# Down phases of a two-layer encoder: six sums of tiles that lie on the chip go from adding transfers to VectorE, and the weights' adding transfers are issued in another order

## The chip, the cores and the metric

The kernel runs on one core of one Trainium2 chip. The metric is the device time of one launch in microseconds (us). All arithmetic that counts is float32; a float32 product is built on TensorE (PE) from a high part and a low part of each factor, so that one product takes three matmuls (high by high, high by low, low by high).

## The reference

Two layers of a streaming encoder for 512 + 64 = 576 token columns, width 1024, hidden width 2816. Each layer has a gated feed-forward block before and one after the token mixing:

```python
def ffn_half(x, g, wg, wu, wd):
    h = rmsnorm(x, g)
    return x + 0.5 * ((jax.nn.silu(h @ wg) * (h @ wu)) @ wd)

def layer(...):
    h = ffn_half(h, n1, w1g, w1u, w1d)
    ...                                  # z = rmsnorm(h) @ w_in, three kinds of mixing, h += m @ w_out
    h = ffn_half(h, n2, w2g, w2u, w2d)
```

The change touches the product with `wd`, called the down phase here. There are four of them (two layers, two feed-forward blocks).

## The kernel before

Activations lie transposed: features on the 128 partitions, tokens along the free axis. A down phase multiplies the 1024 x 2816 matrix `wd` (transposed) by the 2816 x 576 matrix `hidden`. It does so in Winograd's form of Strassen's algorithm: both factors are cut in quarters (tokens into EARLY and LATE halves of 288, hidden rows into two halves of 11 tiles of 128, output columns into two halves of 512), and seven products of quarters or of sums of quarters take the place of eight.

**Stages, groups, units.** The seven products are the stages M2, M1, M7, M6, M5, M3, M4, in this order. A stage has three groups n (4, 4 and 3 tiles of hidden rows; n runs from 0 to 20 over the phase), a group has two units u (two of the four output tiles each). One unit of a 4-tile group is 24 matmuls of 128x128 by 128x288. For each unit ScalarE (ACT) copies the weights to `w_high` (`unit_high`, L1224), VectorE (DVE) subtracts to make `w_low` (`unit_low`, L2125). The units use a ring of four buffers. For each group ACT and DVE do the same for the hidden rows (`part_high` L1215, `part_low` L2119, tile `down_operand`). VectorE and ScalarE run their lists in program order; a wait holds everything behind it.

**Where the sums come from.** Sums of weight quarters are made by transfers: `wz` (tile `down_block`) is loaded once for M1, and then receives three adding transfers, one quarter after the other, for M7, M6 and M3. Each is issued by GpSimd (POOL) with `accum_op=add`, three groups each, and each must wait until the units of the group before it in the same place have been split. The weights of M5 (groups 12, 13, 14; tile `down_weights`) are loaded by SyncE (SP) and then receive one adding transfer each (`wd_added`). So a phase has 12 adding transfers of weights. All transfers that POOL issues are in one queue (software_dynamic, q0), all that SP issues in another (hardware_dynamic, q1); both run on the same 16 DMA engines.

**Sums of hidden rows** (`part_sum`, L2099 to L2107) are made by VectorE, except the fourth, T4 (for stage M4), which is three adding transfers `hidden<-hidden`. **Sums of products**: ACT copies finished products from PSUM (`keep_product`, L1234) into `acc11`, `acc_u`, `acc22`, `acc21` (tiles `down_c`, `down_u`); adding transfers `down_c<-down_u` make acc11, acc21 and acc22 out of them; VectorE scales them (`scale_sums`, L2138), and another adding transfer each (`h<-down_c`) puts them on the residual vectors `h`. `pair_sum` and `pair_out` (L2132 to L2152) are VectorE's sums of `down_u` with PSUM.

**POOL's list in a down phase** is `down` in the gpsimd block (L1008 is the adding transfer of weights, L1012 the adding transfer from tile to tile). SP's list is `down` in the sync block (L786, L801).

**After a down phase** comes the mixing (phases 0 and 2), whose first weights are split by ACT (`high`, L1078) and POOL (`low`, L965), or the next layer's gate and up products, or the end.

## Time and profile before

| | |
|---|---|
| median of 3 runs | 2064.92 us (2062.72 to 2065.92) |
| the profiled execution | 2065.86 us, of which the program's span is 2064.1 us |
| PE busy | 1991.1 us, 96% of the span |
| DVE busy | 1653.6 us, 80% |
| ACT busy | 1042.5 us, 51% |
| POOL busy | 460.9 us, 22% |
| software_dynamic queue | 66.79 MB, 18.2% of 16 engines over the span |

Busy time is the union of an engine's instructions; register, branch, semaphore and transfer-issuing instructions do not count. The profile names for each instruction how long its engine was idle before it and what released it. The first down phase runs from 271.9 us to about 408.4 us of the span; the other three begin near 893.4, 1281.6 and 1904.5 us.

### The profile page before, as it was taken

To read this page: it belongs to the slowest core of one execution; us is meant where nothing else is said; L and a number is where in the kernel's file an instruction comes from. 1 tells how busy PE (TensorE), PEld (TensorE's weight loads), DVE (VectorE), ACT (ScalarE), POOL (GpSimd) and SP (SyncE) were. 2 spreads that over 40 slices of the span, in tenths; PEclk is the share of its full clock that TensorE was granted. 3 is DMA by queue.
4 is the path that set the end of the run, shared out by engine and by line. 5 is a ranking of instruction groups with operands and counts; after the bars stand their busy time and mean duration, and the time that the engine had idled before them with its cause. 6 is when DMAs were issued, how large, how long until landed. Compare 5 with 4: busy or idle time off the path is not lost. (4 is left out here: it accounts for less than half of the span.)

```text
span 2064.1 us, 39923 instructions
## 1 busy us (share of the span) xinstructions
PE 1991.1 (96%) x14990; PEld 1933.3 (94%) x14990; DVE 1653.6 (80%) x2307; ACT 1042.5 (51%) x1787; POOL 460.9 (22%) x302
## 2 busy tenths in 40 slices
PE   9999998899999999998999999898999999999987
PEld 7999998899889999998999999898987899999987
DVE  7999985856667999985799999667567599999666
ACT  6544454564646544454564444455545464444453
POOL 1222212142112222212112221222411122221220
PEclk9999999999999999999999999999999999999998
DMA  4323389552112323279623233993321123233992
GB/s 133 103 82 101 102 231 202 117 125 66 34 54 82 99 85 102 92 232 203 146 83 102 82 101 127 255 215 81 89 58 44 62 74 99 93 101 98 269 197 73
DMA packets 223473, 242.12 MB, mean 117 GB/s; under 512 B 36096, under 2 KB 175104, under 8 KB 223360
## 3 DMA queue, kind: packets, MB, share of 16 engines
q1 hardware_dynamic: 184064, 171.68, 26.7%
q0 software_dynamic: 37184, 66.79, 18.2%
q10 hardware_dynamic: 2112, 2.10, 0.3%
q8 instruction: 77, 1.26, 0.2%
q14 instruction: 36, 0.29, 0.0%
HBM read 216.28 MB, written 3.62 MB: 107 GB/s over the span
## 5 line engine op out<-in xcount | busy, mean ns | idle before, releaser
L1644 PE MATMUL pair<-t_parts,chunk_high 128*128 128x288 f32 x4480 | 893.9, 296 | 2.3 <-issue 1.7
L1644 PEld LDWEIGHTS pair<-t_parts,chunk_high 128*128 128x128 f32 x4480 | 719.9, 189 | 4.0 <-DVE chunk_low L2209 3.7
L1644 PE MATMUL pair<-t_parts,chunk_low 128*128 128x288 f32 x2240 | 661.9, 295 | 0.0
L1780 PE MATMUL pair<-down_operand,w_high 128*128 128x288 f32 x2112 | 429.5, 299 | 37.5 <-DVE down_operand L2119 37.5
L1644 PEld LDWEIGHTS pair<-t_parts,chunk_low 128*128 128x128 f32 x2240 | 421.7, 188 | 0.0
L1130 ACT ACTIVATE chunk_high<-chunk_sum 128x512 fp32r<-128x512 f32 x320 | 199.5, 631 | 380.3 <-DVE chunk_sum L2197 184.7
L971 POOL TENSOR_TENSOR chunk_low<-set_raw,chunk_high 128x512 fp32r<-128x512 f32 x160 | 228.7, 1439 | 716.1 <-ACT chunk_high L1130 716.1
L1780 PEld LDWEIGHTS pair<-down_operand,w_high 128*128 128x128 f32 x2112 | 344.7, 191 | 39.4 <-DVE down_operand L2119 39.4
L1780 PE MATMUL pair<-down_operand,w_low 128*128 128x288 f32 x1056 | 314.7, 298 | 0.0
L2209 DVE TENSOR_TENSOR chunk_low<-chunk_sum,chunk_high 128x512 fp32r<-128x512 f32 x320 | 207.1, 689 | 7.8
L1780 PEld LDWEIGHTS pair<-down_operand,w_low 128*128 128x128 f32 x1056 | 202.2, 191 | 0.0
L965 POOL TENSOR_TENSOR w_low<-raw,w_high 128x1024 fp32r<-128x1024 f32 (+1 forms) x46 | 114.6, 2495 | 346.3 <-ACT w_high L1078 346.3
L2125 DVE TENSOR_TENSOR w_low<-down_block,w_high 128x1024 fp32r<-128x1024 f32 (+1 forms) x96 | 107.0, 1132 | 91.2 <-ACT w_high L1224 91.2
L1224 ACT ACTIVATE w_high<-down_block 128x1024 fp32r<-128x1024 f32 (+1 forms) x96 | 93.9, 982 | 109.3 <-DMA down_block<-in_w_down_dram 70.1
L1130 ACT ACTIVATE chunk_high<-set_raw 128x512 fp32r<-128x512 f32 x240 | 145.8, 620 | 0.0
L1215 ACT ACTIVATE down_operand<-hidden 128x1152 fp32r<-128x1152 f32 (+1 forms) x72 | 78.0, 1083 | 85.4 <-PE pair L1780 74.7
L2119 DVE TENSOR_TENSOR down_operand<-hidden,down_operand 128x1152 fp32r<-128x1152 f32 (+1 forms) x72 | 90.3, 1254 | 34.1 <-ACT down_operand L1215 34.1
L1593 PE MATMUL pair<-x_high,w_high 128*128 128x288 f32 x448 | 100.0, 306 | 7.3 <-POOL w_low L965 7.3
L1149 ACT ACTIVATE outputs<-outputs 128x576 f32<-128x576 f32 x88 | 59.3, 687 | 87.4 <-DVE outputs L2278 87.3
L1593 PE MATMUL pair<-x_high,w_low 128*128 128x288 f32 x448 | 97.5, 300 | 0.0
L1593 PE MATMUL pair<-x_low,w_high 128*128 128x288 f32 x448 | 97.4, 300 | 0.0
L1008 POOL DMA_DIRECT2D down_block<-in_w_down_dram x36 | 48.5, 1348 | 211.2 <-DVE w_low L2125 167.5
(297 smaller groups left out, 3398.7 us busy)
## 6 DMA issues: line engine op xcount, KB each, us to landing
set_raw<-in_w_gate_dram SPq DMA_DIRECT2D x44, 1024.0 KB, 5.3
set_raw<-in_w_up_dram SPq DMA_DIRECT2D x43, 1024.0 KB, 5.3
down_block<-in_w_down_dram POOLq DMA_DIRECT2D x24, 1024.0 KB, 11.2
down_weights<-in_w_down_dram SPq DMA_DIRECT2D x20, 1024.0 KB, 11.4
raw<-in_w_in_dram SPq DMA_DIRECT2D x20, 512.0 KB, 3.9
down_weights<-in_w_down_dram SPq DMA_DIRECT2D x12, 768.0 KB, 4.8
down_block<-in_w_down_dram POOLq DMA_DIRECT2D x12, 768.0 KB, 10.3
down_block<-in_w_down_dram SPq DMA_DIRECT2D x8, 1024.0 KB, 8.1
```

The costliest lines, as they stand in the source:

```text
L965: nc.gpsimd.tensor_tensor(**low_of(s, slot_size(s))).then_inc(low_ready, 1)
L971: nc.gpsimd.tensor_tensor(out=cl[:, j], in0=set_raw[b][:, :, int(j == A12), 0:P], in1=ch[:, j].bitcast(F32), op=ALU.subtract).then_inc(low ...
L1130: nc.scalar.activation(ch[:, j], src, ACT.Copy).then_inc(chunk_high, 1)
L1149: nc.scalar.activation(g, g, ACT.Silu).then_inc(silu_done, 1)
L1215: nc.scalar.activation(parts_of(n)[0], hid[:, tiles, cols], ACT.Copy).then_inc(x_high, 1)
L1224: nc.scalar.activation(ring_part(wh, u), src, ACT.Copy).then_inc(w_high, 1)
L1593: mm = nc.tensor.matmul(ps[p][:, half, 0:HALF], w, x[:, half * HALF:(half + 1) * HALF], start=first and k == 0 and q == 0, stop=last and k ...
L1644: mm = nc.tensor.matmul(out, c[:, j, p, :], tr[p // 2][:, seat(p), x, t, :], start=p == 0 and n == 0, stop=p == KP - 1 and n == 2)
L1780: mm = nc.tensor.matmul(out, wt, x[:, k, :], start=g == 0 and k == 0 and i == 0, stop=g == GROUPS - 1 and k == GROUP_K[g] - 1 and i == 2)
L2119: nc.vector.tensor_tensor(low, hid[:, tiles, cols], high.bitcast(F32), ALU.subtract).then_inc(x_low, 1)
L2125: nc.vector.tensor_tensor(ring_part(wl, u), src, ring_part(wh, u).bitcast(F32), ALU.subtract).then_inc(w_low, 1)
L2209: nc.vector.tensor_tensor(cl[:, j], src, ch[:, j].bitcast(F32), ALU.subtract).then_inc(low_by_dve, 1)
```

## The change

Per down phase:

- The three sums of products (c11, c21, c22) and the three groups of T4 are VectorE instructions (`more_sums`, and `part_sum` with `i >= T4_SUM`) instead of adding transfers. ACT makes six copies of products instead of eight (acc21 is written by VectorE as `acc_u + acc22`).
- Three tile-to-tile adding transfers are left, those onto `h`; they are at the end of POOL's list.
- POOL's adding transfers of weights are issued in the order M7, M6, M5 (groups 12 to 14), M3, where it was M7, M5, M6, M3.
- SP issues the loads of groups 12, 13 and 14 after the three adding transfers of M7 have landed. Group 18's load, next in SP's list, comes behind them.
- VectorE makes `w_low` of unit 38 before the first `pair_out`, not between the two.
- In phases 0 and 2 ACT splits the first two weight slots of the mixing after the 5th and 7th vector of `h`, not after the 7th and 8th.

```diff
-T3_SUM, T2_SUM, T1_SUM = 0, 3, 6
-COPIED_AT = (5, 6, 11, 12, 17, 17, 18, 18)
+T3_SUM, T2_SUM, T1_SUM, T4_SUM = 0, 3, 6, 9
+COPIED_AT = (5, 6, 11, 12, 17, 18)
@@ SP, down
-                lows_made(sp, ph, 4)
+                lows_made(sp, ph, 6)
+                for signal in wz_added:
+                    sp.wait_ge(signal, 16 * (3 * ph + 1))
                 group(12, KH, second)
-                lows_made(sp, ph, 6)
                 group(13, KH, second)
                 group(14, KH, second)
@@ POOL, down
                 add_to_block(M7, KH, second)
+                add_to_block(M6, 0, second)
                 for n in (12, 13, 14):
                     b, rows = W_BUFFER[n], GROUP_K[n % GROUPS]
                     pool.wait_ge(wd_in[b], 16 * (W_LOADS[b] * ph + W_LOAD_OF[n]))
                     add_to(wd[b][:, 0:rows, :], 4 * (n % GROUPS), rows, second, wd_added[n % GROUPS])
-                add_to_block(M6, 0, second, [0])
-                pool.wait_ge(m_copied, len(COPIED_AT) * ph + 4)
-                add_part(acc11, acc_u, c11_added)
-                add_to_block(M6, 0, second, [1, 2])
-                sums_made(pool, ph, "c11:scale")
-                add_part(h[:, 0:4, LATE], acc11, c11_added)
                 add_to_block(M3, 0, first)
-                for g in range(GROUPS):
...
-                    add_part(hid[:, rows, LATE], hid[:, KH + rows.start:KH + rows.stop, LATE], t4_added[g])
...
+                for name, dst, part, signal in (("c11", h[:, 0:4, LATE], acc11, c11_added), ("c21", h[:, 4:KD, LATE], acc21, c21_added),
+                                                ("c22", h[:, 4:KD, EARLY], acc22, c22_added)):
+                    sums_made(pool, ph, f"{name}:scale")
+                    stand_alone(pool)
+                    nc.gpsimd.dma_start(dst, part[:, :, :], accum_op=ALU.add).then_inc(signal, 16)
@@ DVE, part_sum
+                else:
+                    dve.wait_ge(x_sum, N_XSUMS * ph + T2_SUM + g + 1)
+                    ins = nc.vector.tensor_tensor(hid[:, rows, LATE], hid[:, rows, LATE], b11, ALU.add)
@@ DVE
+            def more_sums(ph, name):
+
+                if name == "c11":
+                    dve.wait_ge(m_copied, len(COPIED_AT) * ph + 4)
+                else:
+                    sums_made(dve, ph, {"c21": "u2:1", "c22": "u4:1"}[name])
+                    dve.wait_ge(m_copied, len(COPIED_AT) * (ph + 1))
+                dst, add = {"c11": (acc11, acc11), "c21": (acc21, acc22), "c22": (acc22, acc22)}[name]
+                nc.vector.tensor_tensor(dst[:, :, :], acc_u[:, :, :], add[:, :, :], ALU.add).then_inc(m_sum, 1)
@@ DVE, down
-                sums_first = {3: [T2_SUM], 4: [T2_SUM + 1], 5: [T2_SUM + 2], 6: [T1_SUM], 7: [T1_SUM + 1], 8: [T1_SUM + 2]}
+                sums_first = {3: [T2_SUM], 4: [T2_SUM + 1], 5: [T2_SUM + 2], 6: [T1_SUM], 7: [T1_SUM + 1], 8: [T1_SUM + 2],
+                              10: [T4_SUM], 11: [T4_SUM + 1], 14: [T4_SUM + 2]}
@@ DVE, down, end
+                unit_low(ph, 38)
                 pair_out(ph, 0)
-                unit_low(ph, 38)
                 pair_out(ph, 1)
@@ ACT, down_to_mixing
+                    if m == 4:
+                        high(layer, ZIN)
                     if m == 6:
-                        high(layer, ZIN)
-                    if m == 7:
                         high(layer, ZIN + 1)
```

POOL's list of one down phase before: `down_block` is the block for M7, M6 and M3, `down_weights_79` to `_81` are groups 12 to 14 of M5, the rest goes from tile to tile.

```order
19 L1008 DMA down_block<-in_w_down_dram 128x4x512 x2
20 L1008 DMA down_block<-in_w_down_dram 128x3x512
21 L1008 DMA down_weights_79<-in_w_down_dram 128x4x512
22 L1008 DMA down_weights_80<-in_w_down_dram 128x4x512
23 L1008 DMA down_weights_81<-in_w_down_dram 128x3x512
24 L1008 DMA down_block<-in_w_down_dram 128x4x512
25 L1012 DMA down_c_88<-down_u 128x1152
26 L1008 DMA down_block<-in_w_down_dram 128x4x512
27 L1008 DMA down_block<-in_w_down_dram 128x3x512
28 L1012 DMA h<-down_c_88 128x4x288
29 L1008 DMA down_block<-in_w_down_dram 128x4x512 x2
30 L1008 DMA down_block<-in_w_down_dram 128x3x512
```

And POOL's list of the same phase in the changed kernel:

```order
19 L1007 DMA down_block<-in_w_down_dram 128x4x512 x2
20 L1007 DMA down_block<-in_w_down_dram 128x3x512
21 L1007 DMA down_block<-in_w_down_dram 128x4x512 x2
22 L1007 DMA down_block<-in_w_down_dram 128x3x512
23 L1007 DMA down_weights_79<-in_w_down_dram 128x4x512
24 L1007 DMA down_weights_80<-in_w_down_dram 128x4x512
25 L1007 DMA down_weights_81<-in_w_down_dram 128x3x512
26 L1007 DMA down_block<-in_w_down_dram 128x4x512 x2
27 L1007 DMA down_block<-in_w_down_dram 128x3x512
28 L1033 DMA h<-down_c_88 128x4x288
29 L1033 DMA h<-down_c_89 128x4x288
30 L1033 DMA h<-down_c_90 128x4x288
```

M6's three transfers have moved ahead of M5's three, and between the weights' transfers none from tile to tile is left.

SP's list around the loads of groups 12, 13, 14 and 18 in the changed kernel; `down_weights_79` to `_82` are these four groups, `down_block` the three loads for M1 ahead of them. Before, the row of group 12 had the wait `[waits down_low]` alone.

```order
31 L800 DMA down_block<-in_w_down_dram 128x4x512 x2
32 L800 DMA down_block<-in_w_down_dram 128x3x512
33 L785 DMA down_weights_79<-in_w_down_dram 128x4x512 [waits down_block_added2,down_block_added1,down_low,down_block_added0]
34 L785 DMA down_weights_80<-in_w_down_dram 128x4x512
35 L785 DMA down_weights_81<-in_w_down_dram 128x3x512
36 L785 DMA down_weights_82<-in_w_down_dram 128x4x512 [waits prod_ready,down_used]
```

Nothing has changed places here, but four loads, group 18's among them, stand behind the landing of M7's adding transfers.

VectorE's list in the changed kernel where M6 ends and M5 begins: `w_low_57` and `_58` from `down_weights_79` are units 24 and 25 (group 12, M5's first), and row 214 is the second group of T4.

```order
208 L2090 TENSOR_TENSOR hidden<-hidden 128x4x288
209 L2108 TENSOR_TENSOR w_low_58<-down_block,w_high_54 128x1024
210 L2102 TENSOR_TENSOR down_operand_86<-hidden,down_operand_86 128x864
211 L2108 TENSOR_TENSOR w_low_55<-down_block,w_high_51 128x768
212 L2108 TENSOR_TENSOR w_low_56<-down_block,w_high_52 128x768
213 L2108 TENSOR_TENSOR w_low_57<-down_weights_79,w_high_53 128x1024
214 L2090 TENSOR_TENSOR hidden<-hidden 128x4x288
215 L2102 TENSOR_TENSOR down_operand_87<-hidden,down_operand_87 128x1152
216 L2108 TENSOR_TENSOR w_low_58<-down_weights_79,w_high_54 128x1024
```

Rows 208 and 214 are new; row 214 stands between unit 24's low part and the operand of M5's first group.

## Rows read from the trace of the kernel before

**Rows 1.** Waits of PE, whole span: total, times, longest.

```profile
PE pair L1780 <- DVE down_operand L2119: 37.5, 8, 8.7
PE pair L1593 <- POOL w_low L965: 7.3, 2, 3.7
PE pair L1780 <- DVE w_low L2125: 6.7, 6, 1.5
```

**Rows 2.** Timeline, M6's first units in phase 0: start, length, engine.

```profile
328.67 1.06 ACT L1224 ACTIVATE w_high<-down_block 128x1024 fp32r<-128x1024 f32 x1 [13.14 <-DMA down_block<-in_w_down_dram]
...
329.75 1.22 DVE L2125 TENSOR_TENSOR w_low<-down_block,w_high 128x1024 fp32r<-128x1024 f32 x1 [13.01 <-ACT w_high L1224]
...
330.90 1.05 DVE L2107 SCALAR_TENSOR_TENSOR hidden<-hidden 128x864 f32<-128x864 f32 x1
...
331.86 1.35 DVE L2119 TENSOR_TENSOR down_operand<-hidden,down_operand 128x1152 fp32r<-128x1152 f32 x1
...
333.27 0.61 PE L1780 MATMUL pair<-down_operand,w_high 128*128 128x288 f32 x1 [8.34 <-DVE down_operand L2119]
```

**Rows 3.** Timeline of POOL in phase 0: its adding transfers, as issued.

```profile
290.29 1.45 POOL L1008 DMA_DIRECT2D down_block<-in_w_down_dram  x1 [32.56 <-DVE w_low L2125]
...
299.75 1.27 POOL L1008 DMA_DIRECT2D down_block<-in_w_down_dram  x1 [3.42 <-issue]
300.49 4.46 POOL L1008 DMA_DIRECT2D down_weights<-in_w_down_dram  x3
307.12 1.31 POOL L1008 DMA_DIRECT2D down_block<-in_w_down_dram  x1 [2.16 <-issue]
```

**Rows 4.** DMA issues, window 290.3 to 290.4: count, KB, us to landing.

```profile
down_block<-in_w_down_dram POOLq DMA_DIRECT2D x1, 1024.0 KB, 10.4
```

**Rows 5.** DMA issues, window 300.5 to 302.2: the one of 299.75.

```profile
down_block<-in_w_down_dram POOLq DMA_DIRECT2D x1, 768.0 KB, 9.8
```

**Rows 6.** DMA issues, window 307.2 to 307.3.

```profile
down_block<-in_w_down_dram POOLq DMA_DIRECT2D x1, 1024.0 KB, 21.4
```

**Rows 7.** Windows: busy of PE, PEld, DVE, ACT, POOL; PEclk, DMA share, GB/s.

```profile
271.90:324.90 53.00, 53.00 (x399) 52.78 (x397) 40.08 (x40) 25.64 (x29) 12.70 (x10) 1.00 1.07 270
277.00:290.00 13.00, 13.00 (x100) 13.00 (x99) 12.96 (x15) 7.98 (x10) 0.00 (x0) 1.00 1.05 389
303.00:323.00 20.00, 20.00 (x152) 20.00 (x152) 12.51 (x12) 8.57 (x10) 6.71 (x6) 1.00 1.13 206
...
358.00:360.00 2.00, 2.00 (x17) 2.00 (x17) 0.00 (x0) 0.71 (x1) 0.00 (x0) 1.00 1.23 200
363.00:367.00 4.00, 4.00 (x32) 4.00 (x31) 1.34 (x2) 1.86 (x3) 0.00 (x0) 1.00 1.12 275
```

**Rows 8.** The same, just after four stalls of PE.

```profile
333.30:337.10 3.80, 3.80 (x16) 3.80 (x17) 3.59 (x3) 1.63 (x4) 0.88 (x2) 0.50 1.13 206
955.00:958.30 3.30, 3.30 (x14) 3.30 (x15) 3.30 (x3) 1.61 (x3) 0.40 (x1) 0.50 1.13 206
...
1966.50:1972.10 5.60, 5.58 (x23) 5.58 (x24) 3.63 (x3) 1.67 (x4) 2.34 (x2) 0.50 1.05 189
412.00:415.60 3.60, 3.54 (x15) 3.57 (x16) 1.86 (x4) 2.98 (x4) 0.96 (x1) 0.53 0.64 143
```

**Rows 9.** Timeline, VectorE, a sum of hidden rows in phase 0.

```profile
278.11 1.35 DVE L2099 TENSOR_TENSOR hidden<-hidden 128x1152 f32<-128x1152 f32 x1
```

**Rows 10.** Timeline, late in phase 0: waits at M3 and in M4.

```profile
372.09 1.36 DVE L2138 SCALAR_TENSOR_TENSOR down_c<-down_c,rms 128x1152 f32<-128x1152 f32 x1 [2.71 <-DMA down_c<-down_u]
...
393.39 0.40 PE L1780 MATMUL pair<-hidden_parts,w_high 128*128 128x288 f32 x1 [1.54 <-DVE w_low L2125]
```

**Rows 11.** Timeline, start of the mixing in layer 0.

```profile
409.58 2.33 POOL L965 TENSOR_TENSOR w_low<-raw,w_high 128x1024 fp32r<-128x1024 f32 x1 [22.05 <-ACT w_high L1078]
409.74 2.49 DVE L2166 TENSOR_TENSOR h<-down_c,h 128x288 f32<-128x288 f32 x1
...
412.06 0.71 PE L1593 MATMUL pair<-x_high,w_high 128*128 128x288 f32 x2 [3.62 <-POOL w_low L965]
```

More of the change, by code:

```diff
@@ L92 @@
 W_LOAD_OF = {0: 1, 2: 1, 12: 3, 13: 2, 14: 1, 18: 1, 19: 3, 20: 1}
-T3_SUM, T2_SUM, T1_SUM = 0, 3, 6
-COPIED_AT = (5, 6, 11, 12, 17, 17, 18, 18)
-N_XSUMS = 9
-M_STEPS = ["c11:scale", "u2:0", "u2:1", "c21:scale", "u4:0", "u4:1", "c22:scale",
+T3_SUM, T2_SUM, T1_SUM, T4_SUM = 0, 3, 6, 9
+COPIED_AT = (5, 6, 11, 12, 17, 18)
+N_XSUMS = 12
+M_STEPS = ["c11:sum", "c11:scale", "u2:0", "u2:1", "c21:sum", "c21:scale", "u4:0", "u4:1", "c22:sum", "c22:scale",
            "c12:0", "c12:scale0", "c12:1", "c12:scale1", "tile:0", "tile:1", "tile:2", "tile:3"]
@@ L622, in build @@
         m_copied, m_sum, tile_done = sem("product_copied"), sem("down_sum"), sem("down_tile_done")
-        t4_added = [sem(f"down_t4_added{g}") for g in range(GROUPS)]
         c11_added, c21_added, c22_added = sem("c11_added"), sem("c21_added"), sem("c22_added")
@@ L812, in down @@
                 sp.wait_ge(x_low, N_GROUPS * ph + 15)
-                for signal in t4_added:
-                    sp.wait_ge(signal, 16 * (ph + 1))
+                sp.wait_ge(x_sum, N_XSUMS * (ph + 1))
                 group(20, 0, second)
@@ L1008, in add_to, with add_to_block @@
                     nc.gpsimd.dma_start(dst, src, accum_op=ALU.add).then_inc(signal, 16)
-                def add_part(dst, src, signal):
-                    stand_alone(pool)
-                    nc.gpsimd.dma_start(dst[:, :, :], src[:, :, :], accum_op=ALU.add).then_inc(signal, 16)
-                def add_to_block(stage, k0, cols, groups=range(GROUPS)):
+                def add_to_block(stage, k0, cols):
                     before = IN_Z[IN_Z.index(stage) - 1]
-                    for g in groups:
+                    for g in range(GROUPS):
                         rows = GROUP_K[g]
@@ L1766, in room @@
                     elif stage == M5:
[L1767 removed]
+                        pe.wait_ge(m_copied, len(COPIED_AT) * ph + 5 + pp)
                     else:
@@ L2103, in part_sum @@
                     ins = nc.vector.scalar_tensor_tensor(out=b11, in0=b12_, scalar=-1.0, in1=b11, op0=ALU.mult, op1=ALU.subtract)
-                else:
+                elif i < T4_SUM:
                     dve.wait_ge(x_low, N_GROUPS * ph + GROUPS * M7 + g + 1)
@@ L2130, in pair_sum @@
                 used_units(dve, ph, 2 * GROUPS * stage + 5 + pp)
-                dve.wait_ge(*((c21_added, 32 * ph + 16) if name == "u4" else (c11_added, 32 * ph + 16)))
+                sums_made(dve, ph, {"u2": "c11:sum", "u4": "c21:sum"}[name])
                 nc.vector.tensor_tensor(part, halves(pp + 2 * (stage % 2)), part, ALU.add).then_inc(m_sum, 1)
+            def more_sums(ph, name):
+                if name == "c11":
+                    dve.wait_ge(m_copied, len(COPIED_AT) * ph + 4)
+                else:
+                    sums_made(dve, ph, {"c21": "u2:1", "c22": "u4:1"}[name])
+                    dve.wait_ge(m_copied, len(COPIED_AT) * (ph + 1))
+                dst, add = {"c11": (acc11, acc11), "c21": (acc21, acc22), "c22": (acc22, acc22)}[name]
+                nc.vector.tensor_tensor(dst[:, :, :], acc_u[:, :, :], add[:, :, :], ALU.add).then_inc(m_sum, 1)
             def scale_sums(ph, name):
                 part, cols, sign = {"c11": (acc11, LATE, 0.5), "c21": (acc21, LATE, -0.5), "c22": (acc22, EARLY, -0.5)}[name]
-                dve.wait_ge({"c11": c11_added, "c21": c21_added, "c22": c22_added}[name], 32 * ph + 16)
+                sums_made(dve, ph, f"{name}:sum")
                 nc.vector.scalar_tensor_tensor(out=part[:, :, :], in0=part[:, :, :], scalar=sign, in1=rms[:, cols].unsqueeze(1).broadcast_to([P, 4, HALF]),
@@ L2144, in pair_out @@
                 used_units(dve, ph, 2 * GROUPS * M3 + 5 + pp)
-                dve.wait_ge(c22_added, 32 * ph + 16)
+                sums_made(dve, ph, "c22:sum")
                 nc.vector.tensor_tensor(part, halves(2 + pp), part, ALU.add).then_inc(m_sum, 1)
@@ L2418, in down @@
                         part_sum(ph, T3_SUM + 2)
-                    elif n == 8:
+                    elif n == 7:
+                        more_sums(ph, "c11")
+                    elif n == 9:
                         scale_sums(ph, "c11")
-                    elif n == 14:
+                    elif n == 12:
+                        more_sums(ph, "c21")
+                    elif n == 13:
                         scale_sums(ph, "c21")
+                    elif n == 15:
+                        more_sums(ph, "c22")
                     elif n == 16:
```

27 lines of the change are left out of this document (6 added, 21 removed).

## The prediction

> **What bounds the kernel now.** I read the page first. PE is busy 96% of the span, so only PE's idle time, and the time in which it runs at a lower clock, can be won. The waits of PE over the whole span [rows 1] say where it is idle: 37.5 us before `down_operand` of the down phases, 7.3 us before the mixing's first `w_low`, 6.7 us before a `w_low` of the down phases. Nothing else there is over 5 us.
>
> The timeline of the longest of these waits [rows 2] shows what is late. It is the first unit of M6. ACT waits 13.14 us for an adding transfer into `down_block`; it lands, ACT splits (1.06), VectorE makes the low part (1.22), then a sum of hidden rows (1.05), then the operand's low part (1.35), and PE starts after 8.34 us of idleness, 4.6 us after ACT did and some 4.8 us after the landing. The same stands in all four phases: eight waits in all, 37.5 us, of which four are M6's (longest 8.7), some 34 us; the other four are short.
>
> Why is it late? POOL's timeline [rows 3] has M6's first transfer issued at 307.12, but behind M5's three, issued from 300.49, which PE needs only a stage later. It lands after 21.4 us [rows 6], at 328.5; M7's first, issued at 290.29 to an empty queue, took 10.4 [rows 4]. So the order in POOL's list costs about 11 us of landing.
>
> The stall has a second price. After it the granted clock is 0.50, that is 1.2 GHz in place of 2.4, for 3.3 to 5.6 us [rows 8] (four phases, one row left out, 16.8 us together). At half clock half of that is lost: 8.4 us.
>
> **The change, part by part.**
>
> *M6 ahead of M5, sums taken off the queue.* Adding transfers alone move at 206 GB/s, plain loads alone at 389 [rows 7]; 1024 KB (1.049 MB) are 5.1 us of the one, 2.7 us of the other. M6's first transfer waits for unit 13 to be split, as before, so it is issued at 307.1. M7's last lands at 299.75 + 9.8 = 309.5 [rows 3, 5]. M6's first would land at 307.1 + 10.4 = 317.5 alone. But SP's four loads (12, 13, 14, 18; 3840 KB) are issued from 309.5 on, where they ran before M7's transfers earlier. How do the two queues share? In 363 to 367 a load and hidden-row transfers ran together at 275 GB/s [rows 7]; the load's packets are 2048 bytes, the others' 1152. Alone they make 190 and 174 packets per us (389 and 200 GB/s over these sizes), one for one that would be 91 pairs per us, and 275 GB/s are 86. So the queues take turns packet by packet, and 1024 KB of adding beside loads takes 5.1 + 2.7 = 7.8 us. M6's first then lands near 320, is ready on PE at 320 + 4.8 = 324.8; PE ends M7 at 324.9 [rows 7]. M6's second lands near 328 (needed with 2.3 us of splitting before 331.3), the third near 334 (before 337.7). **M6's stall goes**: 34 + 8.4 = 42.4 us. I take it whole; the margin is under 1 us.
>
> *M5 behind M6 and behind its own loads.* This is the new wait. M5's first transfer is fourth in the queue, 3840 KB with itself, and by then the 3840 KB of loads have had as many turns. From the issue of M6's first: 307.1, plus the fixed part of M7's first (10.4 - 5.1 = 5.3), plus 3.93 MB / 206 = 19.1, plus 3.93 MB / 389 = 10.1, makes 341.6. Behind it stand ACT's split 1.06, the low part 1.22, T4's second group 1.35 (new; it stands just there in VectorE's list) and the operand 1.35: 5.0 us, so PE can start M5 at 346.6. Three stages take 53.0 us [rows 7], one 17.6, so PE ends M6 at 342.5. **Stall 4.1 us.** A gap of 3.62 us had 3.6 us at clock 0.53 behind it [rows 8, 11], one of 1.54 had none, so I add 1.8: 5.9 a phase, 24 us in four. Bounds: if loads cost the transfers nothing, M5's first lands at 331.5 and there is no stall (0 us); if each transfer takes half as long again beside loads as I have it, it lands near 350, 12.5 a stall with the clock, 50 us. I take 24, as the mixed window is the nearest row. Behind the stalled instructions stand ACT's next splits and VectorE's T4 and c21 sums, which M4 and the stores to `h` need a stage later; POOL, waiting for group 12's load (landed near 320), holds M5's and M3's transfers, the latter issued near 336, landed near 357, needed after 360. Group 19's load comes later and has a stage to spare.
>
> *VectorE's six sums.* A sum of 128x1152 is 1.35 us [rows 9]; five such and one of 864 (1.05) are 7.8 us a phase, 31 us in all. PE's matmuls hide them: VectorE is busy 40.08 of 53.0 us in the first three stages [rows 7]. Of the later ones M5 is by count among the fullest: low parts of four units at 1.22 and two at three quarters of it make 6.7, three operands 3.75, the pair sums about 1.4, c21's sum and scaling 2.7, T4's third group 1.05, in all 15.6 us to 17.6 of PE; M3 comes to 16. I charge 1 us in all for late low parts. The two copies fewer on ACT are off the path: ACT is busy 25.64 of 53.0 us [rows 7].
>
> *Waits for the sums' transfers.* VectorE waited 2.71 us for `down_c<-down_u` [rows 10], and PE had a short gap in M3 behind it: the four short waits of [rows 1], 37.5 - 34 = 3.5 us. They go.
>
> *Unit 38 before the first `pair_out`.* PE's gap of 1.54 in M4 [rows 10] is for this unit, which stood behind the three instructions of the first `pair_out`. Of the 6.7 us of such waits [rows 1] I take 5.
>
> *The mixing's first slot.* PE waits 3.62 us for POOL's `w_low` [rows 11] and runs at 0.53 behind it for 3.6: 5.4 a phase, 10.8 in two. ACT splits about 6 us earlier now, while the last stage runs. But VectorE's sum beside POOL's instruction takes 2.49 us [rows 11], where one four times as large takes 1.35 [rows 9]; this now falls ahead of the end of M4, among the low parts that the mixing's first matmul needs. I take 8 of the 10.8.
> The Trainium skill ("SBUF — State Buffer", on the shared port pair) says that VectorE and GpSimd lock this pair exclusively and the loser blocks; the 2.49 us agree. The same page warns of VectorE keeping GpSimd from writing the descriptors of its transfers, which would speak against six more sums; by it a transfer could be issued up to one sum, 1.35 us, later, 5 us in four phases. It makes the exception that `tensor_tensor`, the form used here, does not hold what descriptors need, so I keep the sum.
>
> **Sum**, from the profiled execution's 2065.86: - 42.4 - 3.5 - 5 - 8 + 24 + 1 = - 33.9, that is 2032. That execution is 0.9 above the median of the runs, so the prediction is 2031.
>
> **Rivals.**
> 1. *No stall at M5.* For it: the loads start when M7's transfers have drained and may be through early, and where a load takes fewer turns than one for one (86 pairs where 91 would fit) the adding transfers may have been given more. Then 24 us less: 2007. Chance 0.22.
> 2. *M5's stall is larger*, or M6's first unit stays late too, with the clock. The margin at M6 is under 1 us, and the mixed window's packets were smaller. With the stall and clock of 12 us a phase: 2055. Chance 0.18.
> 3. *VectorE becomes the bound* in M5 and M3: 16 us of work to 17.6 leaves small waits behind each group. At 0.5 us in each of six groups: 12 us, 2043. Chance 0.07.
> 4. *Slower than before.* One mechanism: M5's first transfer lands so late that what M6 won is given back. The sum without any stall is 2007, so each phase must lose over 14.5 us; M5 would have to start at 355, its transfer land at 350 or later with more half clock than I have seen behind. It needs loads and transfers to take 15 us a megabyte together, twice what the mixed window gives. 2070. Chance 0.04.
> 5. *No change*: the waits come back one stage later in full. Chance 0.02.
> The main case has the rest, 0.47; its own range is 2020 to 2044.
>
> **How the numbers follow.** The predicted time is the main case. The range takes rival 1 and most of rivals 2 and 3 and leaves out the worst: 2004 to 2054. A measurement of this kernel tells apart about 0.2%, 4 us. Faster by more than that is all but rivals 4 and 5: 0.94; same 0.02; slower 0.04.
>
> **What would show it.** In the changed kernel's trace: PE's wait of 8 us before M6 gone, M6's first adding transfer landing 12 to 14 us after issue in place of 21; loads of groups 12 to 14 issued at M7's landing, near 309.5 in phase 0; a wait of ACT for a transfer into `down_weights` near 338 to 341, PE idle about 4 us at M5's start and clock 0.50 behind it; no wait at `down_c`; PE idle under 1 us where the mixing begins. If ACT never waits for `down_weights`, rival 1 is right; if PE still waits at M6, the sharing of queues costs more than I have it. The prediction is wrong most easily in that one number, 10.1 us for the loads' turns, since it decides both margins.

## The result, and the profile after

| | before | changed |
|---|---|---|
| median of the runs | 2064.74 us (2062.72 to 2065.92, 4 runs) | 2049.51 us (2047.72 to 2050.21, 4 runs) |
| span of the profiled execution | 2064.1 us | 2047.4 us |
| ratio of the times, with its 95% interval | | 0.9926, 0.9909 to 0.9943 |

The change makes the kernel 15.2 us (0.74%) faster. The prediction said 34 us faster, 2031. The sign and the range (2004 to 2054) hold; the size is less than half of what was forecast, so a part of the argument is wrong, and the rest of this text finds which.

The page of the changed kernel, engines' busy time and count, and the queue of the adding transfers:

```profile
PE 1990.4 (97%) x14990; PEld 1933.0 (94%) x14990; DVE 1678.5 (82%) x2331; ACT 1038.5 (51%) x1779; POOL 435.5 (21%) x278
...
q0 software_dynamic: 29632, 53.22, 14.6%
```

What PE waits for, whole span (total, times, longest), which answers to [rows 1]:

```profile
PE pair L1760 <- DVE down_operand L2102: 16.6, 5, 4.2
PE pair L1590 <- DVE sq_sum L2064: 9.0, 2, 4.7
PE pair L1760 <- DVE w_low L2108: 6.9, 4, 2.1
PE pair L1573 <- DVE x_low L2058: 3.9, 4, 1.1
```

Of the 37.5 us at `down_operand` 16.6 are left, and of the wait for POOL's `w_low` at the mixing's start nothing. But 9.0 us at `sq_sum` are new, and the waits for a `w_low` in the down phases are as long in sum as before. The first and the last of these are not at their old places, as the timelines show.

POOL's timeline in phase 0, which answers to [rows 3]; M6's three transfers come first now, then M5's three:

```profile
307.21 1.31 POOL L1007 DMA_DIRECT2D down_block<-in_w_down_dram  x1 [5.94 <-DVE w_low L2108]
312.21 1.28 POOL L1007 DMA_DIRECT2D down_block<-in_w_down_dram  x1 [3.70 <-DVE w_low L2108]
317.57 1.26 POOL L1007 DMA_DIRECT2D down_block<-in_w_down_dram  x1 [4.07 <-issue]
320.47 1.31 POOL L1007 DMA_DIRECT2D down_weights<-in_w_down_dram  x1 [1.64 <-DMA down_weights<-in_w_down_dram]
328.96 1.28 POOL L1007 DMA_DIRECT2D down_weights<-in_w_down_dram  x1 [7.19 <-DMA down_weights<-in_w_down_dram]
```

The DMA issues from 307.2 and from 320.4 (KB, us to landing), which answer to [rows 6]:

```profile
down_block<-in_w_down_dram POOLq DMA_DIRECT2D x1, 1024.0 KB, 9.8
...
down_weights<-in_w_down_dram POOLq DMA_DIRECT2D x1, 1024.0 KB, 21.4
```

M6's first transfer took 9.8 us in place of 21.4 and landed at 317.0, where the prediction had 320. One of the five waits above is still M6's, 1.44 us in phase 2; the same kernel run again (e11) does not have it. The 21.4 us now stand at M5's first, which landed at 320.47 + 21.4 = 341.9; the prediction had 341.6. While M5's first transfer was on its way, the two queues moved these packets (count, MB, share of 16 engines) from 321 to 341 us:

```profile
q0 software_dynamic: 1320, 2.61, 70.3%
q1 hardware_dynamic: 1308, 2.60, 39.1%
```

That is one packet of a load for one of an adding transfer, as the forecast had it. What the late landing causes, in the timeline of M5's first unit:

```profile
342.03 1.06 ACT L1204 ACTIVATE w_high<-down_weights 128x1024 fp32r<-128x1024 f32 x1 [6.44 <-DMA down_weights<-in_w_down_dram]
...
343.12 1.23 DVE L2108 TENSOR_TENSOR w_low<-down_weights,w_high 128x1024 fp32r<-128x1024 f32 x1 [6.41 <-ACT w_high L1204]
...
344.26 1.35 DVE L2090 TENSOR_TENSOR hidden<-hidden 128x1152 f32<-128x1152 f32 x1
...
345.53 1.35 DVE L2102 TENSOR_TENSOR down_operand<-hidden,down_operand 128x1152 fp32r<-128x1152 f32 x1
...
346.94 0.61 PE L1760 MATMUL pair<-down_operand,w_high 128*128 128x288 f32 x1 [4.20 <-DVE down_operand L2102]
```

PE stands still for 4.20 us (forecast 4.1), behind the forecast four instructions, at the forecast place in VectorE's list. Windows just behind the stalls of the four phases (columns as in [rows 7], clock third from the end), which answer to [rows 8]:

```profile
346.90:350.10 3.20, 3.16 (x13) 3.16 (x14) 2.86 (x3) 2.83 (x3) 0.00 (x0) 0.50 1.14 208
965.70:971.30 5.60, 5.60 (x23) 5.60 (x24) 5.02 (x6) 3.06 (x3) 0.00 (x0) 0.50 1.13 207
1350.50:1353.60 3.10, 3.10 (x13) 3.10 (x14) 2.97 (x4) 3.01 (x3) 0.00 (x0) 0.50 1.12 205
1969.00:1974.80 5.80, 5.80 (x24) 5.80 (x25) 4.65 (x5) 3.06 (x3) 0.00 (x0) 0.50 1.12 206
```

**Where the time went.** Both traces hold 14,990 matmuls in the same order, so the start of the n-th one can be compared in both, and a difference between two such starts belongs to the stage between them. This was done for every kernel of this text. In e4, e8, e9 and e10 PE's list has one projection at another place in the mixing (50 matmuls or so behind M4), so for these the last column is read at the 200th matmul behind M4, where the order has long been the same again; the others are read at the 81st, which makes under 1 us of difference to them. Differences to the kernel before in us, the four down phases added up; M4 is cut at its unit 40, and what falls before the first down phase is in no column but the span:

| kernel | M6 | M5 | M3 | M4 to unit 40 | M4 from unit 40 | behind the phases | span |
|---|---|---|---|---|---|---|---|
| forecast | -42.4 | +24 | -3.5 | -5 | 0 | -8 | |
| changed | -40.8 | +24.1 | -4.6 | -6.7 | +5.4 | +6.0 | -16.7 |
| e1_late_highs | -42.5 | +25.9 | -4.6 | -6.7 | +6.9 | -1.2 | -22.6 |
| e2_early_loads | -42.5 | 0.0 | -4.6 | -6.7 | +5.3 | +5.9 | -43.6 |
| e3_unit40_first | -42.4 | +23.1 | -4.6 | -6.7 | +6.8 | +3.7 | -20.9 |
| e4_v_before_sum | -42.5 | +24.3 | -4.6 | -6.7 | +5.3 | -1.5 | -26.2 |
| e5_order_alone | -42.5 | 0.0 | +59.6 | -1.6 | -0.1 | -0.8 | +13.8 |
| e6_sums_alone | +0.7 | 0.0 | -4.6 | -1.5 | -0.1 | -0.3 | -7.2 |
| e7_unit38_back | -42.5 | +22.5 | -4.6 | -1.5 | +0.2 | +3.3 | -22.8 |
| e8_together | -42.5 | 0.0 | -4.6 | -6.7 | +2.8 | +1.7 | -49.4 |
| e9_loads_v | -42.5 | 0.0 | -4.6 | -6.7 | +6.4 | -5.8 | -54.0 |
| e10_loads_v_38 | -42.5 | 0.0 | -4.6 | -1.5 | +0.3 | -1.9 | -51.1 |
| e11_changed_again | -42.4 | +24.8 | -4.6 | -6.7 | +5.5 | +5.0 | -18.4 |
| e12_load18_later | -42.5 | +6.4 | -0.1 | -6.7 | +7.0 | +5.5 | -31.8 |

Each row is one execution; the changed kernel and e11 are the same program and differ by up to 1.6 us in a column, so smaller differences say nothing.

Of the difference between forecast and result, 17 us in the executions profiled, 14.0 are the mixing's (in the column behind the phases, the mixing of the two layers has +3.5 and +3.2, the program's end -0.7), and 3.7 are M4's. M6, M3 and VectorE's load are within 2 us, M5 within 0.1.

**The mixing.** The place where the forecast 8 us should have come from, in the timeline of layer 0, which answers to [rows 11]:

```profile
395.50 0.40 PE L1760 MATMUL pair<-hidden_parts,w_high 128*128 128x288 f32 x1 [1.42 <-DVE w_low L2108]
...
396.13 3.16 POOL L964 TENSOR_TENSOR w_low<-raw,w_high 128x1024 fp32r<-128x1024 f32 x1 [16.16 <-ACT w_high L1059]
...
396.96 2.95 DVE L2058 SCALAR_TENSOR_TENSOR x_low<-h,gains,x_high 128x576 fp32r<-128x576 f32 x1
...
400.69 0.81 DVE L2058 SCALAR_TENSOR_TENSOR x_low<-h,gains,x_high 128x576 fp32r<-128x576 f32 x1
...
403.81 0.53 PE L1573 MATMUL pair<-x_high,w_high 128*128 128x288 f32 x2 [0.83 <-DVE x_low L2058]
406.41 2.54 DVE L2159 TENSOR_TENSOR h<-down_c,h 128x288 f32<-128x288 f32 x1
...
412.18 0.76 DVE L2064 TENSOR_TENSOR sq_sum<-sq_sum,sq_tmp 128x576 f32<-128x576 f32 x1 [0.82 <-ACT sq_tmp L1072]
...
415.63 0.76 DVE L2064 TENSOR_TENSOR sq_sum<-sq_sum,sq_tmp 128x576 f32<-128x576 f32 x1 [0.82 <-ACT sq_tmp L1072]
416.45 0.85 PE L1590 MATMUL pair<-sq_sum,mean_d 128*128 128x288 f32 x1 [4.65 <-DVE sq_sum L2064]
```

POOL's `w_low` is ready before PE ends M4, and the mixing's first matmul follows M4's last (402.68) after 1.1 us where it took 3.9 before. This is what the forecast said, and here it stopped reading. PE then does its first projection and comes to the mean of the squares, which needs the last tile of `h` by way of VectorE, ACT and VectorE again. That chain had set the time already. The same place in the kernel before:

```profile
415.45 2.19 DVE L2084 TENSOR_TENSOR sq_sum<-sq_sum,sq_tmp 128x576 f32<-128x576 f32 x1 [0.82 <-ACT sq_tmp L1091]
...
420.86 1.24 PE L1610 MATMUL pair<-sq_sum,mean_d 128*128 128x288 f32 x4 [0.66 <-DVE sq_sum L2084]
```

Before, the mean began 420.86 - 408.15 = 12.7 us behind M4's last matmul, and PE had only 0.66 us to wait for it: the 3.62 us of [rows 11] and the half clock behind them lay beside this chain, and were no loss. Now it begins 416.45 - 402.68 = 13.8 us behind. The matmul 32 places behind the mean's first is 17.5 us behind M4's last before (425.66) and 21.0 after (423.68), which is the +3.5 of layer 0: 1.1 from the chain, and 2.4 from the clock, which the new wait of 4.65 us halved where the old one of 0.66 had not:

```profile
416.40:421.80 5.40, 5.35 (x18) 4.78 (x19) 2.19 (x1) 4.39 (x6) 3.61 (x2) 0.50 0.41 90
```

The 1.1 us are two things. POOL's instruction at 396.13 stretches VectorE's `x_low` to 2.95 us, 2.1 over the 0.81 of the next one, and the last tile's sum into `h` starts 406.41 - 402.68 = 3.7 us behind M4's end, where it started 1.6 behind it [rows 11]: 2.1 later. From there to the mean it takes 10.0 us, before 11.1, since the `sq_sum` of 2.19 us above is not stretched any more.

**M4.** The gap at unit 38 [rows 10] is gone and one of 1.42 us stands at unit 40 (395.50, above). VectorE was without pause on the way there, 17.65 of 18 us in this window:

```profile
385.00:403.00 18.00, 16.55 (x123) 16.08 (x121) 17.65 (x24) 8.98 (x12) 3.16 (x1) 1.00 0.14 30
```

### The profile page after: what moved, and what is told of

The parts are those of the page before. It is cut to its first block, busy times and chain, and to the rows that moved or that the text cites. A ratio compares the mean times of both kernels' runs of the same rounds, so it can differ in the third digit from the quotient of the medians.

```text
span 2047.4 us, 39891 instructions
## 1 busy us (share of the span) xinstructions
PE 1990.4 (97%) x14990; PEld 1933.0 (94%) x14990; DVE 1678.5 (82%) x2331; ACT 1038.5 (51%) x1779; POOL 435.5 (21%) x278
## 3 DMA queue, kind: packets, MB, share of 16 engines
HBM read 216.28 MB, written 3.62 MB: 107 GB/s over the span
## 4 chain that ended last, share of the span: by engine, by line
PE 78%; DVE 8%; DMA 8%; ACT 3%; issue 3%; DVEq 0%; SPq 0%; POOL 0%; ACTq 0%; POOLq 0%
PE pair L1624 43%; PE pair L1760 14%; PE pair L1573 14%; DMA down_weights<-in_w_down_dram 6%; PE pair L1914 1%; DMA down_block<-in_w_down_dram 1%; DVE t_parts L2237 1%; PE pair L1894 1%; DVE w_low L2108 1%; PE pair L1905 1%; ACT square L1066 1%; PE pair L1900 1%; DVE x_low L2058 1%; PE pair L1937 1%; PE pair L1922 1%
## 5 line engine op out<-in xcount | busy, mean ns | idle before, releaser
L1760 PE MATMUL pair<-down_operand,w_high 128*128 128x288 f32 x2112 | 429.5, 299 | 16.6 <-DVE down_operand L2102 16.6
L2108 DVE TENSOR_TENSOR w_low<-down_block,w_high 128x1024 fp32r<-128x1024 f32 (+1 forms) x96 | 106.9, 1131 | 20.9 <-ACT w_high L1204 19.4
L1204 ACT ACTIVATE w_high<-down_block 128x1024 fp32r<-128x1024 f32 (+1 forms) x96 | 94.0, 983 | 51.8 <-PE pair L1760 28.5
L2108 DVE TENSOR_TENSOR w_low<-down_weights,w_high 128x1024 fp32r<-128x1024 f32 (+1 forms) x68 | 76.3, 1125 | 25.9 <-ACT w_high L1204 25.8
```

The source lines that it names most:

```text
L1204: nc.scalar.activation(ring_part(wh, u), src, ACT.Copy).then_inc(w_high, 1)
L1760: mm = nc.tensor.matmul(out, wt, x[:, k, :], start=g == 0 and k == 0 and i == 0, stop=g == GROUPS - 1 and k == GROUP_K[g] - 1 and i == 2)
L2108: nc.vector.tensor_tensor(ring_part(wl, u), src, ring_part(wh, u).bitcast(F32), ALU.subtract).then_inc(w_low, 1)
```

## The experiments

All compute the whole of the reference. The medians stand against runs of the kernel before on the same chip, whose medians were 2064.4 to 2065.0.

### What made M5 late: e2 and e12

The theory of the forecast is that the loads of groups 12, 13, 14 and 18 take turns with the adding transfers. e2 puts the loads of 12 to 14 back to where they stood before:

```
-lows_made(sp, ph, 6)
-for signal in wz_added: sp.wait_ge(signal, 16 * (3 * ph + 1))
+lows_made(sp, ph, 4)
 group(12, KH, second)
+lows_made(sp, ph, 6)
 group(13, KH, second)
```

> The changed kernel with SyncE's order of before: the loads of groups 12, 13, 14 and 18 are issued once units 3 and 5 are split, not after the landing of M7's adding transfers. Changed kernel: 2049.5 us. Theory: M5's stall (15 us and some 10 us of half clock) comes from these loads taking turns with M6's and M5's adding transfers; with the loads through before them, M5's first adding transfer lands about 10 us earlier (near 332 in phase 0), PE has no gap at M5, and the time falls by 22 to 27 us (2022 to 2028). Rival: the loads only move the delay to M7's adding transfers, so that PE waits at M7 or M6, and less than half of it is won (over 2037).

Measured: 2021.38 us (2021.18 to 2022.53), ratio 0.9791, 0.9775 to 0.9807; 28 us under the changed kernel, 26 under the same run again (e11). Its waits of PE have no `down_operand` left at all (the longest shown), and M5's first transfer, issued at 317.46, took 12.8 us:

```profile
PE pair L1589 <- DVE sq_sum L2063: 9.0, 2, 4.6
```

```profile
down_weights<-in_w_down_dram POOLq DMA_DIRECT2D x1, 1024.0 KB, 12.8
```

So the whole of M5's +24 comes from this one edit in SP's list, which the change itself made: the loads wait for M7's transfers and then run beside M6's. In e2 both turns and readiness differ, since M5's transfers also wait for these loads. e12 keeps the late loads and moves only group 18's (1024 KB, needed for M4, two stages after M5) behind the adding of group 12:

```
 used_units(sp, ph, 2)
+sp.wait_ge(wd_added[0], 16 * (ph + 1))
 group(18, 0, second)
```

> The changed kernel with the load of group 18 alone issued behind the landing of M5's first adding transfer. Theory: the two queues take turns packet by packet; without these 1024 KB M5's first transfer lands 2.0 to 2.7 us earlier (near 339.5 in place of 341.9 in phase 0, some 19.5 less 2.5 us after issue), PE's stall at M5 falls from 4.2 to some 1.8 us a phase, and part of the half clock behind it goes: 9 to 18 us under the changed kernel. Rival: loads and adding transfers do not hinder each other in this measure, and M5's stall is the queue of adding transfers alone; then nothing changes.

Measured: 2034.32 us (2033.47 to 2035.66), ratio 0.9855, 0.9838 to 0.9871; 13 us under the same changed kernel run again beside it (e11, below). M5's first transfer is issued at 319.79 and takes 17.5 us:

```profile
down_weights<-in_w_down_dram POOLq DMA_DIRECT2D x1, 1024.0 KB, 17.5
```

```profile
342.30:346.00 3.70, 3.68 (x27) 3.68 (x28) 2.99 (x4) 2.98 (x3) 0.00 (x0) 1.00 1.09 261
```

The stall shrinks to 0.95 us at 342.32, and behind it the clock stays whole (the window above). The two traces are 1.4 us apart by then (M6's first transfer is issued at 305.83 here, at 307.21 there), so the landing is compared from that issue: 34.7 us in the changed kernel, 31.5 here. Taking 1024 KB of another queue away brought it 3.2 us forward, where 2.0 to 2.7 were expected. With the packets counted above, turn-taking is shown. M3 gives 4.5 us of it back (table): in phase 0 ACT waits there 4.62 us for a transfer into `down_block`, and PE has a gap of 1.02 us at M3's second group. That transfer lands 56.6 us after M6's first was issued, 56.1 in the changed kernel, so it is no later than it was; PE now comes to it sooner, and group 18's load, issued at 337.44, takes its turns there. M5's +24.1 in the changed kernel is 15.1 us of waits (4.20, 4.03, 3.29, 3.62) and 8.9 of half clock (half of the 17.7 us of windows above).

### Why the sums had to leave the queue: e5 and e6

The forecast gave 3.5 us to taking the sums off the queue and 42.4 to the order. e5 is the kernel before with the new order alone, sums still adding transfers:

```
 add_to_block(M7, KH, second)
+add_to_block(M6, 0, second, [0])
+pool.wait_ge(m_copied, len(COPIED_AT) * ph + 4)
+add_part(acc11, acc_u, c11_added)
+add_to_block(M6, 0, second, [1, 2])
 for n in (12, 13, 14): ...
-add_to_block(M6, 0, second, [0])
-pool.wait_ge(m_copied, len(COPIED_AT) * ph + 4)
-add_part(acc11, acc_u, c11_added)
-add_to_block(M6, 0, second, [1, 2])
```

> The kernel before with one edit: GpSimd issues M6's adding transfers (and the one from tile to tile that stands among them) ahead of M5's three. All sums stay transfers, SyncE's loads stay early. Theory: the order in GpSimd's list alone made M6's stall; with the loads out of the way M5's transfers are in time too, so that the 34 us of waits and 8 us of half clock go: 2020 to 2028 from 2064.5. Rival: the sums' transfers, which now hold M5's and M3's back by some 3 us each, make a new wait at M5 or M3 and keep it over 2035; then taking the sums off the queue was needed.

Measured: 2079.69 us (2077.08 to 2081.52), ratio 1.0073, 1.0056 to 1.009: slower than the kernel before. The theory fell; the rival was right in kind, though it did not put the time above the kernel before either. M6's stall is gone, but PE waits four times 14 us in M3:

```profile
PE pair L1780 <- DVE down_operand L2119: 56.0, 4, 15.5
```

In phase 0 VectorE waits for c21's sum, which is still a transfer, here VectorE's, POOL's and the DMA issue's rows:

```profile
375.99 1.36 DVE L2138 SCALAR_TENSOR_TENSOR down_c<-down_c,rms 128x1152 f32<-128x1152 f32 x1 [16.82 <-DMA down_c<-down_u]
```

```profile
343.77 0.91 POOL L1012 DMA_DIRECT2D down_c<-down_u  x1 [2.38 <-DVE down_u L2132]
```

```profile
down_c<-down_u POOLq DMA_DIRECT2D x1, 576.0 KB, 32.2
```

When the sum's 576 KB are issued, seven transfers ahead of them have not landed (one onto `h`, M3's three, T4's three), and they land after 32.2 us, at 375.96. Their place in POOL's list is the same as before. What changed is when VectorE wants them: before, it began to wait at 369.38 and they landed at 372.07; here it begins at 359.17, since PE is 10 us further on without M6's stall, and they land 3.9 us later still. The queue as a whole was the next limit behind that stall. e6 is the other half, the changed kernel with M5 ahead of M6 again, early loads, and unit 38 and the splits of the projection's weights at their old places:

```
 add_to_block(M7, KH, second)
-add_to_block(M6, 0, second)
 for n in (12, 13, 14): ...
+add_to_block(M6, 0, second)
```

> The changed kernel with only its sums kept: six sums a phase on VectorE, three transfers onto h at the end; GpSimd's weights in the order M7, M5, M6, M3, SyncE's loads early, unit 38 and the mixing's first splits where they were before. Theory: M6's first transfer is still behind M5's three and lands some 21 us after issue, so M6's stall stays whole; only the short waits at c21's sum go: 2058 to 2063. Rival: with 3.3 MB a phase fewer in the queue M6's wait shrinks by several us a phase (under 2050).

Measured: 2060.1 us (2058.83 to 2061.66), ratio 0.9981, 0.9972 to 0.9991. The sums alone win 4.4 us, at the short waits of M3 and M4 (table); M6's stall stays:

```profile
PE pair L1759 <- DVE down_operand L2101: 33.7, 4, 8.8
```

Order alone costs 15 us, sums alone win 4, and both with early loads (e2) win 43. They are not two terms of a sum: the order is worth its 42 us only because the sums that VectorE needs do not stand in that queue any more.

### What bounds the mixing's start: e1 and e4

Theory: the chain from the last tile of `h` to `sq_sum` bounds it, and POOL's early `w_low` costs it time. e1 undoes the early split of the projection's weights on ACT:

```
-if m == 4: high(layer, ZIN)
-if m == 6: high(layer, ZIN + 1)
+if m == 6: high(layer, ZIN)
+if m == 7: high(layer, ZIN + 1)
```

> The changed kernel with one edit undone: ScalarE splits the first two weight slots of the mixing after the 7th and 8th vector of h again. Changed kernel: 2049.5 us. Theory: what ends the mixing's start is not the first product's weights but the chain of squares up to the mean (sq_sum), which runs on VectorE and ScalarE; the early split puts GpSimd's w_low among VectorE's instructions of that chain and delays them by about 2 us. Then PE waits some 3 us for w_low at the first product again, the wait for sq_sum shrinks from 4.65 us to under 1.5, and the time falls by 2 to 7 us in two phases (2043 to 2048). Rival: the first product's start is what counts, as the prediction had it; then the time rises by some 8 us (2057).

Measured: 2042.94 us (2042.37 to 2043.53), ratio 0.9895, 0.9879 to 0.9912. Its waits of PE, and in layer 0 the `x_low` that took 2.95 us above:

```profile
PE pair L1760 <- DVE down_operand L2102: 15.9, 4, 4.4
PE pair L1573 <- POOL w_low L964: 7.4, 2, 3.7
```

```profile
396.87 0.81 DVE L2058 SCALAR_TENSOR_TENSOR x_low<-h,gains,x_high 128x576 fp32r<-128x576 f32 x1
```

The 7.4 us for POOL's `w_low` are back, the 9.0 for `sq_sum` are gone, and the kernel is 6.6 us faster, 4.3 against e11; the times of the two kernels do not overlap. So the wait at the mixing's start costs nothing, and the edit against it did harm. The trace also settles what POOL's instruction did: with nothing of POOL's beside it `x_low` takes 0.81 us, the instructions between it and the last tile's sum are the same, and that sum starts 1.6 us behind M4's end (404.19 - 402.56), where it started 3.7 in the changed kernel.

e4 leaves the splits early and changes only PE's list: the projection that needs no mean, `z:v`, comes before the mean of `sq_sum`.

```
-for step in MIX:
+order = [x for x in MIX if x != "z:v"]
+order.insert(order.index("sumx"), "z:v")
+for step in order:
```

> The changed kernel with PE alone reordered in the mixing: the product z:v (6.4 us of matmuls) stands before the mean of sq_sum, not behind it. Changed kernel: 2049.5 us. Theory: PE waits 4.65 and 4.36 us for sq_sum, and runs at half clock for 6.8 us behind each, only because it has no work left there; z:v fills the gap, and 9 us of waits and up to 6.8 us of lost clock go, less what later steps need of the mean: 2036 to 2043. Rival: everything behind the mean is a chain through it (root, reciprocal, rotation), so that PE waits later by what it saves here: within 3 us of the changed kernel.

Measured: 2039.2 us (2036.75 to 2039.93), ratio 0.9874, 0.9857 to 0.989, as expected. The wait for `sq_sum` is filled with work. Of the later ones here, the one for `kT` is 2.52 us in layer 1, with half clock behind it:

```profile
PE pair L1842 <- DVE kT L2648: 3.0, 2, 2.5
...
PE pair L1573 <- ACT rms L1447: 1.7, 2, 0.8
```

```profile
1425.90:1429.00 3.10, 3.06 (x13) 3.06 (x14) 1.74 (x3) 1.55 (x2) 0.28 (x1) 0.51 0.54 160
```

Counted to the 81st matmul behind M4, PE is 4.3 us (layer 0) and 4.4 us (layer 1) ahead of the kernel before. That is not what is won: behind the later waits, at the 200th, it is 2.2 us ahead in layer 0 and 1.4 us behind in layer 1, where the changed kernel was 3.1 and 3.2 behind. So the mixing costs about what it did before the change, and the edit's gain of 8 to 10 us is mostly that it takes the harm away. The wait for `kT` differs between kernels with the same list there (2.52 us in e4, 2.53 in e8, 2.65 in e10, 0.47 in e9); why was not followed. Whether the early `w_low` pays in this order is not shown: no run has this order with the late splits.

### M4: e3 and e7

e3 puts the low part of unit 40 ahead of the tiles of `x`:

```
 down(ph)
+unit_low(ph, 40)
 lows(0)
 lows(1)
 tile_out_of(ph, 0)
 square_of(0)
-unit_low(ph, 40)
 lows(2)
```

> The changed kernel with one move on VectorE in phases 0 and 2: the low part of unit 40 stands before the first two low parts of x, not behind five instructions. Changed kernel: 2049.5 us. Theory: PE's wait of 1.4 us for a low part in M4 has only moved from unit 38 to unit 40; with unit 40 earlier it goes in these two phases, but the chain to sq_sum behind it is the same number of VectorE instructions, so that the mixing's start gives most of it back: 0 to 3 us in all. Rival: M4's end sets the chain, then the whole 2.9 us are won; or the gap moves on to unit 41.

Measured: 2046.63 us (2045.16 to 2048.32), ratio 0.9917, 0.99 to 0.9933. In the two phases that the edit touches the gap is not gone, it stands at unit 41 and is as long:

```profile
396.04 0.53 PE L1760 MATMUL pair<-hidden_parts,w_high 128*128 128x288 f32 x2 [1.44 <-DVE w_low L2108]
```

e7 puts unit 38 back behind the first `pair_out`:

```
 part_low(ph, 20)
-unit_low(ph, 38)
 pair_out(ph, 0)
+unit_low(ph, 38)
```

> The changed kernel (2049.5 us) with unit 38's low part between the two pair_out again. Theory: VectorE's run of instructions at the end of a down phase is full, and moving one low part only moves PE's wait: the gap of 1.4 to 2.1 us comes back at unit 38 and goes at unit 40, and the time is the same within 3 us. Rival: unit 38's place was worth 1.5 us a phase, and the time rises by 5 to 7 us.

Measured: 2044.63 us (2043.3 to 2047.77), ratio 0.9909, 0.9893 to 0.9926. Against 2049.5 neither theory nor rival fits; against the same kernel run again (e11, 2047.2) the theory does. The gaps of 1.42 to 2.1 us at unit 40 become pairs of small ones, eight with 5.9 us in all:

```profile
PE pair L1760 <- DVE w_low L2108: 5.9, 8, 1.0
```

For M4 as a whole e7 has -1.5 + 0.2 = -1.3 in the table, the changed kernel -6.7 + 5.4 = -1.3 as well, and e5 and e6, also with unit 38 at its old place, -1.7 and -1.6. So moving unit 38 was worth nothing.

e11 is the changed kernel once more, as a mark for small differences.

> The changed kernel as it is, beside the others of this call on the same chip: 2047 to 2050. It shows how far small differences between runs of different calls can be trusted.

Measured: 2047.2 us (2046.4 to 2047.88), ratio 0.9915, 0.9899 to 0.9932. Against this, e3 (-0.6) is no difference, and e7 (-2.6) with ranges that touch is at most a small one. VectorE is full in M4, and what is moved ahead makes the next thing late.

### The gains together: e8, e9, e10

e9 is e2 and e4 in one; e8 has units 40 and 41 early besides, and e10 has unit 38 back instead.

> The changed kernel with SyncE's loads early (measured alone 2021.4), PE's z:v before the mean of sq_sum (alone 2039.2, 10 us under the changed kernel) and VectorE's low parts of units 40 and 41 earlier in phases 0 and 2. Theory: the gains lie in different places and add up: 2049.5 - 28 - 10 - 1 = 2010, 2006 to 2014. Rival: with M4's gap gone the chain to sq_sum is later against PE, and z:v's cover is too short: 2015 or more.

> The changed kernel with SyncE's loads early and PE's z:v before the mean of sq_sum, unit 40 and 41 left where the change has them. Theory: these two are what is worth doing, the sum of the two alone is 2049.5 - 28 - 10 = 2011; 2009 to 2014, the same as with units 40 and 41 moved (2013.5) within 3 us. Rival: moving units 40 and 41 won 4 us there, so that this one is 2017.

> As the one with early loads and z:v before the mean, with unit 38's low part between the two pair_out again. Alone this edit gave 2044.6 against 2049.5, of which the trace puts 2 to 3 us at M4 and the mixing and the rest at other places. 2 to 5 us under the same kernel without it: 2006 to 2009. Rival: no difference.

Measured: e8 2013.46 us (2012.79 to 2016.67), ratio 0.9752, 0.9736 to 0.9769; e9 2013.23 (2012.03 to 2016.55), 0.9757, 0.9741 to 0.9773; e10 2014.28 (2012.4 to 2014.73), 0.9754, 0.9737 to 0.977. They can't be told apart: e8 and e9 came out as their theories had it, and e10's 2 to 5 us for unit 38 did not come. In e8 the time of M4's gap comes back as a wait for `x_low` where the mixing starts:

```profile
PE pair L1572 <- DVE x_low L2059: 5.4, 2, 2.8
```

e9 is the simplest, 51.8 us faster than the kernel before (2065.03) and 34 faster than the change as made. The two edits add up: against e11, e2 is 25.8 us faster and e4 8.0, together 33.8, and e9 is 34.0.

## Why the prediction was right and wrong

- **M6's stall** (forecast -42.4, measured -40.8): right, by the mechanism given. In phase 0 the transfer landed 3 us sooner than forecast; in phase 2 PE still waited 1.44 us, which is most of the difference to the -42.5 of the other runs.
- **M5's new stall** (+24, +24.1): right in cause, place and size; e2 and e12 show the cause. The figure for two queues in turn, 7.8 us for 1024 KB beside loads, was made from windows with other packets and held for M5 (34.7 us from the issue of M6's first transfer to the landing, forecast 34.5), not for M6's first, which was through before the loads cost it anything (9.8 us). Two outer bounds do not follow from their own figures: transfers that take half as long again beside loads would land near 356, not 350, and a landing at 350 needs 9.6 us a megabyte, not 15. Neither entered the sum. The Trainium skill ("DMA: Bandwidth & Descriptors", on queues, rings and completion order) says that an engine goes round its queues packet by packet; the 1320 and 1308 packets, and the landing 3.2 us sooner with 1024 KB less, agree.
- **M3's short waits** (-3.5, -4.6): right. But the forecast took this for the whole worth of the six sums. e5 shows that the new order also needs them: without them it is 15 us slower than the kernel before. For the change as made the sum came out the same, so the number is right and the reason incomplete.
- **VectorE's load** (+1): nothing to be seen of it in M6, M5 and M3: in e2, where no stall covers it, they stand at -42.5, 0.0 and -4.6.
- **The mixing's first slot** (-8, measured +6.0): the step that failed, 14.0 of the 17 us. It read PE's first wait and took its end for a gain without asking what PE needs next. Before, the wait and its half clock lay beside the chain from `h` to `sq_sum`, with 0.66 us to spare. Its own doubt pointed the right way, POOL's instruction beside VectorE's in M4, but priced it at 2.8 us for both layers; it moved the last tile by 2.1 us in a layer (e1), and with the new wait came the half clock. e1 shows the harm, e4 that the wait can be filled. The split of the +3.5 of layer 0 into 1.1 and 2.4 is read off the traces.
- **Unit 38** (-5, measured -1.3): failed too. The -6.7 before unit 40 came, and +5.4 behind it is the next unit late; e7, e5 and e6, with unit 38 at its old place, come to the same -1.3 to -1.7. The step named what would move and not what stands behind it on an engine with 17.65 of 18 us taken. e3 and e7 show the gap wandering.

## What to carry to other kernels

Before a wait is counted as a gain, go on along the same engine to its next wait: if that one ends with another chain that the first wait only lay beside, nothing is won until the engine has work to put between, and then the waits behind that count too. An order of transfers and what the transfers carry have to be judged together, for the sum that cost 2.71 us [rows 10] kept VectorE waiting for 16.82 us, at the same place in the list, once another stall had gone. And a load that is needed late costs even from another queue: take it out of the stretch in which an adding transfer is due.
